# The transposed corner block of a triangular inverse: from TensorE and ScalarE to VectorE's 32x32 transposes

### What is the reference?

```python
n_mat = jnp.where(strict, -jnp.einsum('nbhid,nbhjd->nbhij', kb, kc) * decay, 0.0)
t_mat = jnp.eye(CHUNK, dtype=f32) + n_mat
p_mat = n_mat
for _ in range(int(math.log2(CHUNK)) - 1):
    p_mat = jnp.einsum('nbhij,nbhjk->nbhik', p_mat, p_mat)
    t_mat = t_mat + jnp.einsum('nbhij,nbhjk->nbhik', t_mat, p_mat)
u = jnp.einsum('nbhij,nbhjd->nbhid', t_mat, vb)
w = jnp.einsum('nbhij,nbhjd->nbhid', t_mat, kb * jnp.exp(gc)[..., None])
...
o = ...  # scan over chunks with a 128x128 state per head
...
ob = swa_sink_attention(qb, kb, vb, attn_sinks, pos_bias)
return x + (jax.nn.sigmoid(gate_a) * ya + jax.nn.sigmoid(gate_b) * yb) @ w_out
```

### Which lines change?

TensorE's four full transposes of `tt` into bank 5, and ScalarE's copy of the corner out of it, are gone. VectorE makes `od` by four operations, each of which transposes the 32x32 blocks of one quarter of the corner, for all four tiles, and writes them on other partitions than it reads (from 0 to 63 onto 64 to 127). They stand between `attention()` and the next `fill(1)` in VectorE's order. The semaphore `ft_done` gives way to `od_ready`, which the outer merge waits for; the inner merge waits for `dec_ready`, and ScalarE's merge copies are counted by two a head and not three.

```diff
+def merge_copies(n1, step):
+
+    return (n1 - 1) * 2 + step
...
-                act.wait_ge(ft_done, n1)
-                act.activation(od[CH:P], bch(5)[CH:P, :, 0:CH], ACT.Copy).then_inc(merge_act, 1)
                 act.wait_ge(tr_done[2], n1)
                 scaled(vr, bch(4), kn, vr_ready)
...
+                def turned_corner():
+                    for a in BLOCKS[0:2]:
+                        for c in BLOCKS[2:4]:
+                            ins = dve.transpose(od[c, :, a], tt[a, :, c])
+                    ins.then_inc(od_ready, 1)
+
...
                 attention()
+                turned_corner()
                 fill(1)
                 quotient(0)
...
                 def inner_in():
 
                     pe.wait_ge(merge_dve, merges(n1, 1))
-                    pe.wait_ge(merge_act, merges(n1, 1))
+                    pe.wait_ge(dec_ready, n1)
...
                 def inner_out():
 
-                    pe.wait_ge(merge_act, merges(n1, 2))
+                    pe.wait_ge(merge_act, merge_copies(n1, 1))
...
                 def merge_in():
 
                     pe.wait_ge(diag_ready, n1)
+                    pe.wait_ge(od_ready, n1)
                     pe.wait_ge(merge_dve, merges(n1, 2))
...
                 def merge_out():
 
-                    pe.wait_ge(merge_act, merges(n1, 3))
+                    pe.wait_ge(merge_act, merge_copies(n1, 2))
...
-                pe.wait_ge(dec_ready, n1)
-                pe.wait_ge(f_ready, n1)
-                for t in range(NT):
-                    ins = pe.transpose(bch(5)[:, t, :], tt[:, t, :], ident)
-                ins.then_inc(ft_done, 1)
                 logits_padded()
                 fill(8)
```

More of the change, by code:

```diff
@@ L321, in build_program @@
         f_ready = sem("f_ready")
-        ft_done = sem("ft_done")
+        od_ready = sem("od_ready")
         pt0_ready = sem("pt0_ready")
```

### What does the profiler show before the change?

How to read it: one execution, slowest core, us unless ns; L and a number is a source line. 1 busy time by engine, 2 the same in 40 slices (tenths; PEclk the granted TensorE clock), 3 DMA queues, 4 the chain that set the end, 5 groups by cost and what they waited for, 6 DMA issues and landing times.

```text
span 2641.3 us, 50170 instructions
## 1 busy us (share of the span) xinstructions
PE 2607.7 (99%) x20320; PEld 2140.7 (81%) x20320; DVE 1340.7 (51%) x3442; ACT 893.8 (34%) x2870; POOL 400.1 (15%) x238
## 2 busy tenths in 40 slices
PE   7999999999999999999999999999999999999998
PEld 6877887788888888888888888888888888888887
DVE  6677777223266666612336666651223666665022
ACT  4454544422244334321114344432112334434101
POOL 3433343343210110000000011000000011000000
PEclk9999999999999999999999999999999999999999
DMA  7555455687643333355563333335545333333554
GB/s 249 190 198 179 170 180 195 248 280 290 245 167 120 127 128 121 129 193 217 179 224 127 121 130 131 131 114 207 209 177 221 133 116 131 132 116 128 200 213 175
DMA packets 78997, 458.41 MB, mean 174 GB/s; under 512 B 13232, under 2 KB 17456, under 8 KB 31792
## 3 DMA queue, kind: packets, MB, share of 16 engines
q1 hardware_dynamic: 65664, 427.85, 45.5%
q10 hardware_dynamic: 13104, 27.36, 3.0%
HBM read 352.42 MB, written 102.76 MB: 172 GB/s over the span
## 4 chain that ended last, share of the span: by engine, by line
PE 91%; DVE 5%; POOL 1%; DMA 1%; issue 1%; ACT 1%; POOLq 0%; DVEq 0%; SPq 0%; ACTq 0%
PE bank L1296 24%; PE bank L1298 23%; PE bank L1297 23%; PE last_banks L1418 3%; PE last_banks L1406 2%; PE bank L1484 1%; PE bank L1394 1%; PE bank L1469 1%; PE bank L1461 1%; PE bank L1530 1%; PE last_banks L1539 1%; PE bank L1520 1%; PE bank L1515 1%; PE last_banks L1536 1%; PE bank L1476 1%
## 5 line engine op out<-in xcount | busy, mean ns | idle before, releaser
L1296 PE MATMUL bank<-hT_hi,w_sl 128*128 128x512 f32 x2112 | 890.0, 421 | 0.0
L1298 PE MATMUL bank<-hT_hi,w_sl 128*128 128x512 f32 x2112 | 827.5, 392 | 0.0
L1297 PE MATMUL bank<-hT_lo,w_sl 128*128 128x512 f32 x2112 | 826.6, 391 | 0.0
L1298 PEld LDWEIGHTS bank<-hT_hi,w_sl 128*128 128x128 f32 x2112 | 396.8, 188 | 87.0
L1296 PEld LDWEIGHTS bank<-hT_hi,w_sl 128*128 128x128 f32 x2112 | 398.1, 188 | 77.1 <-issue 1.0
L1297 PEld LDWEIGHTS bank<-hT_lo,w_sl 128*128 128x128 f32 x2112 | 399.0, 189 | 59.2 <-issue 0.7
L437 POOL TENSOR_TENSOR w_sl<-w_raw,w_sl 128x1024 fp32r<-128x1024 f32 x90 | 218.7, 2434 | 347.6 <-ACT w_sl L518 337.6
L975 DVE SCALAR_TENSOR_TENSOR area<-zraw,stc,area 128x512 f32<-128x512 f32 x288 | 219.7, 763 | 3.3
L456 POOL TENSOR_TENSOR gu<-mk,g_hi 128x512 fp32r<-128x512 f32 x32 | 45.9, 1436 | 644.4 <-DVE nmx L1092 605.2
L1139 DVE SCALAR_TENSOR_TENSOR s_cur<-s_cur,scs,last_banks 128x128 f32<-128x128 f32 x112 | 38.9, 347 | 206.0 <-PE last_banks L1536 206.0
L612 ACT ACTIVATE area<-area 128x512 f32<-128x512 f32 x96 | 60.5, 630 | 218.7 <-DVE area L975 218.7
(11 more groups left out here) (242 smaller groups left out, 4259.6 us busy)
## 6 DMA issues: line engine op xcount, KB each, us to landing
w_sl<-saved_w SPq DMA_DIRECT2D x270, 1024.0 KB, 4.8
saved_w<-w_sl SPq DMA_DIRECT2D x90, 1024.0 KB, 4.9
w_raw<-in_w_tiles SPq DMA_DIRECT2D x90, 512.0 KB, 5.9
area<-in_x ACTq DMA_DIRECT2D x4, 2048.0 KB, 9.6
area<-in_x ACTq DMA_DIRECT2D x14, 512.0 KB, 7.5
out_y<-area ACTq DMA_DIRECT2D x3, 2048.0 KB, 7.3
bias_sb<-in_bias ACTq DMA_DIRECT2D x32, 128.0 KB, 2.2
out_y<-area SPq DMA_DIRECT2D x4, 512.0 KB, 2.7
```

What stands on the lines that cost most here:

```text
L1296: pe.matmul(dst, a_hi, b_hi, start=first, stop=False)
L1297: pe.matmul(dst, a_hi, b_lo, start=False, stop=False)
L1298: return pe.matmul(dst, a_lo, b_hi, start=False, stop=last)
```

### How fast was the old version?

| what | value |
|---|---|
| time, median of 3 | 2640.78 us |
| profiled execution, its own time | 2643.21 us |
| span of the profiled execution | 2641.3 us |
| granted TensorE clock, mean | 0.999 |
| TensorE (PE) busy | 2607.7 us, 99% |
| TensorE weight loads (PEld) | 2140.7 us, 81% |
| VectorE (DVE) busy | 1340.7 us, 51% |
| ScalarE (ACT) busy | 893.8 us, 34% |
| GpSimd (POOL) busy | 400.1 us, 15% |
| transposes of line 1491 (TensorE) | 128, median 272 ns |
| copies of line 704 (ScalarE) | 32, median 378 ns |

### Faster or slower?

New time over old: 1.0069, so slower.

The kernel with the change takes 2658.93 us (median of 4 runs, 2658.78 to 2662.18) against 2640.75 us before: a ratio of 1.0069, 95% interval 1.0057 to 1.0081. The forecast was 2639.5 us with a range of 2633 to 2647, so the time lies outside it, on the slow side.

The account below looks back on a forecast made before the run. TensorE, busy 99% of the span, was taken to set the time. Gains of 3.6 and 1.3 us against a 3.9 us loss in block 0 summed to -1.0 us: 2639.5 us, range 2633 to 2647.

Parts of the forecast that it names:

- What TensorE saves: Four transposes fewer on TensorE per head, ahead of the attention logits: 0.44 us a head, 14.1 us over 32 heads.
- ScalarE's scaled keys: In block 0 the logits would wait for these, so they start only about 0.36 us earlier.
- 0.92 us a head for the four transposes: VectorE, between attention mask and softmax quotient: 0.23 us for each transpose, lengthening its row relative to the logits.
- The strongest way to the other side: Transposes onto other partitions don't overlap: 0.31 us or more each, some 1.3 us a head, 2649 us; slower by over 0.2%: 0.18.
- the forecast's own sum: 21 heads gain 3.6 us, three last heads of blocks 1.3 us, seven heads of block 0 lose 3.9 us: -1.0 us.
- The slack: Blocks 1 to 3, level's copy before TensorE's second power product: 0.65 us, leaving 0.27 us new wait; block 0: none.

### Why was the prediction wrong?

The forecast was no real change, 2639.5 us: TensorE 0.44 us a head shorter, paid back in part by waits for VectorE. The kernel took 2658.93 us, 0.69% more than the 2640.75 us of before.

- **Main cause: VectorE's four transposes stand ahead of the softmax quotient, on the row of operations that TensorE waits for.** Moved one by one into the gaps between the levels of the powers, with all work kept, the kernel took 2626.16 us, 32.8 us less than the change; left out, it took 2626.79 us. The work is free, its place is not. With the four ahead of the quotient, VectorE's row is 1.38 us longer, and TensorE then stands 1.73 us a head for the probabilities in block 0 where it stood 0.48 us.
- **What TensorE saves was forecast rightly.** I put it at 0.44 us a head, 14.1 us in all. Without VectorE's transposes, heads of blocks 1 and 2 came 51.02 us apart instead of 51.47, and the kernel was 14 us faster than before. That ScalarE's scaled keys would be the new thing to wait for in block 0 was also right: TensorE stands 0.67 us for them there, and with the transposes left out a head of block 0 is still 0.41 us shorter (52.94 to 52.53 us).
- **The term that was mis-sized: 0.92 us a head for the four transposes.** They measured 1.38 us. I took 0.23 us for each, from a transpose in place followed by an operation on the same partitions. In the change every transpose starts on another group of 32 partitions than the one before, reading or writing, and none overlaps its neighbour: each lasts 0.30 us and the starts are 0.32 us apart, with 0.11 us more ahead of the first. With four of the same size kept on partitions 0 to 31 the starts were 0.20 us apart and the kernel took 2635.99 us; always read from partitions 0 to 31 and written to 64 to 95, 0.21 us apart and 2647.70 us. The Trainium skill, VectorE: DVE Perf Modes, section "Two Vector instructions with no wait between them", gives this as a rule, which it calls a model: an instruction whose input or output starts in another group of 32 partitions than that of the last one to read or write that memory is held until every earlier one has finished. The traces of these kernels agree: all four transposes of the change are held; with reads from 0 to 31 and writes to 64 to 95 there is a wait only ahead of the first and behind the last; with everything on 0 to 31 there is none.
- **The strongest way to the other side was the one that happened, for a reason that I had half right.** I had named transposes that take their whole time, 1.3 us a head, with 2649 us (1.3 us would have been 0.38 us a head more, not the 0.35 us that I added, so 2650 us), but forecast the other case. The reason I gave was that they write onto other partitions. That alone does not do it: written always from the same group to the same other group, they overlapped. By the forecast's own sum, 1.38 us gives 2640.8 + 21 x 0.29 - 1.3 + 7 x 1.02 = 2653 us (0.29 = 1.38 - 0.65 - 0.44 in the later blocks, 1.02 = 1.38 - 0.36 in block 0). With TensorE kept at its full clock by throwaway products the change took 2653.05 us. That the two agree so closely is partly luck: the runs of that kernel spread over 2.7 us, and part by part the sum fits less well (it has 4.8 us lost in the later blocks, where the traces show 3.7 us, and 7.1 us in block 0, where the wait itself cost 6.6 us).
- **The step that was missing: the clock.** The forecast priced a wait of TensorE at its own length. The longer wait in block 0, 1.73 us and not 0.48, lets TensorE's granted clock fall from 1.00 to 0.50 (2.4 to 1.2 GHz) for about 3.4 us behind five of seven waits. The Trainium skill, TensorE: Matmul & The Clock Gate, section "Part 1: The HAM clock gate", says that the clock has these two levels and goes by how busy the engine has been; the trace agrees. With the wait filled, the low stretches were gone, and the kernel took 5.9 us less. In the profiled executions block 0 was 8.5 us shorter and the whole span 7.2 us; the runs of the two kernels spread over 3.4 and 2.7 us.
- **The slack was read rightly.** The slack is the time by which VectorE's row can grow before TensorE waits longer. I put it at 0.65 us in the later blocks and zero in block 0. Over the four kernels that differ only in these transposes (none, and rows longer by 0.77, 1.01 and 1.38 us) it came out at about 0.7 us and zero.

### What carries over to other kernels?

Count a chain of small VectorE operations by their full duration, not by a distance seen between operations on the same partitions, whenever each starts on another group of 32 partitions than the one before; order or shape them so that the start stays the same, or put them where the engine idles anyway. Work taken off the busiest engine is gained only if what replaces it isn't on the row that this engine waits for: the same four transposes cost 32.8 us ahead of the softmax quotient and nothing in the gaps between the levels of the powers. And a wait of TensorE can cost more than itself, as its clock can fall behind it: in the profiled executions seven waits of 0.37 us were followed by no stretch at half the clock, seven of 1.05 us by one, and seven of 1.73 us by five.

### What did the runs show that I had not expected?

- Two transposes of 32 x 128 elements in a row overlap (0.20 us apart, each 0.26 us) when both stay on the same partitions, and don't (0.32 us apart, each 0.30 us) when the start partition changes between them. That the data cross to other partitions hardly matters from one to the next (0.21 us apart); the price of it, 0.24 us a head, stands ahead of the first and behind the last, next to operations that start on partition 0.
- The same wait doesn't always cost clock: of seven waits in block 0, alike in length, five were followed by the lower clock for 3.4 us or twice that, and two by none. About half of block 0's loss, 8.5 us of 15.1, is the clock's, and what spares two of the seven waits is not shown.
- A tiny VectorE operation (128 x 4 elements, ahead of the new transposes) takes 1.7 to 2.3 us in every head of block 0 and 0.16 us later, and this may be why block 0 has no slack. In the kernel before (timeline, a head of block 0):

```profile
191.93 2.39 POOL L437 TENSOR_TENSOR w_sl<-w_raw,w_sl 128x1024 fp32r<-128x1024 f32 x1 [6.11 <-ACT w_sl L518]
192.31 2.04 DVE L1045 TENSOR_SCALAR qo<-ssq 128x4 f32<-128x4 f32 x1
```

  The operation of GpSimd on the new weights starts first, and both end at the same time, 194.3. The Trainium skill, SBUF — State Buffer, section "SBUF: two separate sides", says that the two engines share a pair of ports, and that between an instruction of GpSimd and one of VectorE in a two-port mode, or with two inputs in SBUF, the one that starts second is blocked for the whole of the other. The times in the trace agree; that this VectorE operation ran in such a mode is not shown, and no run here took GpSimd's work away to test it.
